# Fetching the experts' token rows by indirect DMA in place of gather products, in a two-layer decoder step

## The chip, the cores and the metric

One Trainium2 chip, one core. The metric is the device time of one execution in microseconds (us), as the median of the runs. The engines have short names in the profile: PE is TensorE, DVE is VectorE, ACT is ScalarE, POOL is GpSimd, SP is SyncE. DMAs issued from SP's queue and from POOL's queue run on the same 16 DMA engines.

## What is computed

One inference step over 320 tokens (256 prompt tokens, 8 sequences of 8 sample tokens, 1024 channels) through two layers. Layer 0 ends in a dense SwiGLU, layer 1 in eight SwiGLU experts of which each token uses two. All is float32. The change is in the experts:

```python
probs = softmax(h @ w_router)
top_v, top_i = top_k(probs, 2)
combine = one_hot(top_i) * (top_v / sum(top_v))      # summed over the two: (tokens, 8)
for e in range(8):
    y += combine[:, e:e+1] * (silu(h @ e_gate[e]) * (h @ e_up[e])) @ e_down[e]
```

with e_gate and e_up 1024 x 2816 and e_down 2816 x 1024 for each expert.

## The kernel before

Everything before the experts (modulation, projections, the two mixers, the dense SwiGLU, the norms) is untouched. The experts then run one after another; their 264 weight chunks of 1 MB come through a ring of four buffers. For each chunk SP issues a load (L553), ACT makes w_hi, the chunk rounded to float32r (L1582), DVE makes w_lo, the rest (L1892), and PE uses both (L778 to L780): each product is three, high by high, high by low and low by high. SP may load a buffer again when DVE has made its low part, ACT may write one of three w_hi buffers when PE has used it (w_used). The order of each engine's work is written out by hand.

An expert works on at most 128 of the 320 tokens in a round; only if one is chosen by more are there further rounds (at most three), in a loop around all eight experts. Here there is one round. The router's part (L1247 to L1283 on PE, L2353 to L2404 on DVE) finds which tokens an expert takes and gives each a slot, posm. mark_slots makes from it the slot matrix G, a 0/1 matrix of tokens by slots for each expert. G is used twice: token_map (L1370) makes from it the matrix that scatters an expert's outputs back, and fill (L1285) gathers an expert's input columns with it.

A fill makes a quarter of the gathered input of a pair of experts: for two of the eight channel blocks, five products (high and low rows of the tokens, tok_hi and tok_lo, as the stationary operand, 256 columns of G as the moving one, L1302), ten in all, into one bank. ACT copies the bank out as xg_hi (gathered, L1763) and DVE makes xg_lo from it (L2409). Pair 0 is filled before the first expert. The pairs 1 to 3 are filled while earlier experts run, two fills per expert in experts 0 to 5, in the blocks b = 3 and b = 4 of the six column blocks of an expert, always in bank 0. Experts 6 and 7 have no fill beside them.

turn (L1340) transposes an expert's activations, 128x128 float32 at a time, by products with the identity. POOL writes the states of layer 1 out, makes the last modulated residual (L692), and waits from then to the end of the experts (L697).

Of the kernel before, what the change touches and what calls it, by code (L numbers as in the profile page):

```python
# [5 lines left out]
ALU = mybir.AluOpType  # L6
# [20 lines left out]
def hybrid_trunk(nc, x_prompt, x_sample, state_hgrn, c_prompt, c_sample, w_ada, b_ada, w_in, w_out,  # L27
# [29 lines left out]
    NL = len(LEVELS) + 1  # L57
    DIAG, FINAL = 0, NL - 1
    assert TP == 2 * P and D == NFC * 0 + KD * P and DEPTH == 2 and DFF % CW == 0 and DS == 8

# [114 lines left out]
    with ExitStack() as ctx:  # L175
# [30 lines left out]
        low_rows = wide[0:TS, 0:CW]  # L206
        w_rt = sb("w_rt", [P, KD, NE])

        V_ADA, V_LN1W, V_LN1B, V_LN2W, V_LN2B = 0, NM, NM + KD, NM + 2 * KD, NM + 3 * KD
# [43 lines left out]
        with ExitStack() as c2:  # L253
# [30 lines left out]
            fmv = sb("fmv", [P, NT, 4], c=c2)  # L284
            rounds_i = sb("rounds_i", [P, 1], I32, c=c2)
            with ExitStack() as c4:
                hf = sb("hf", [P, KD, T], c=c4)
                behind_hf = sb("behind_hf", [P, SLOT], c=c4)
            with ExitStack() as c4:
                xg1 = [sb("xg1_hi", [P, KD, 2 * P], F32R, c=c4), sb("xg1_lo", [P, KD, 2 * P], F32R, c=c4)]  # L290
            dT_hi, dT_lo = ([a[:, 0:2 * T].rearrange("p (j t) -> p j t", t=T) for a in pair]
                            for pair in ((y_hi, tok_hi[:, 0, :]), (y_lo, tok_hi[:, 1, :])))
# [111 lines left out]
        d_added = signal("d_added", KD)  # L404
        rt_mm = signal("rt_mm")
        rt_row = signal("rt_row")
        rt_T = signal("rt_T")
# [3 lines left out]
        sel_ready = signal("sel_ready")  # L411
        pos_mm = signal("pos_mm")
        rounds_ready = signal("rounds_ready")
# [4 lines left out]
        y_half = signal("y_half")  # L418
        NF = KD // 2
        gx_mm = signal("gx_mm", NE // 2 * NF)  # L420
        xg_hi_ready = signal("xg_hi_ready", NE // 2 * NF)
# [177 lines left out]
        def _(pool):  # L599
# [41 lines left out]
            link(pool.memset(eps[:, 0:1], LN_EPS))  # L641
            link(pool.memset(eps[:, 2:3], 32.0 * 32.0 * LN_EPS))
            pool.memset(eps[:, 1:2], RMS_EPS).then_inc(consts.sem, 1)
            for l in range(DEPTH):
# [46 lines left out]
            for kk in range(KD):  # L691
                last = pool.tensor_scalar(xT[:, kk, :], xT[:, kk, :], lnA[:, DEPTH - 1, kk:kk + 1],  # L692
                                          lnA[:, DEPTH - 1, KD + kk:KD + kk + 1], ALU.mult, ALU.add)
            last.then_inc(x_ready.sem, 1)
            pool.wait_ge(rounds_ready.sem, 1)
            rounds = pool.value_load(rounds_i[0:1, 0:1], min_val=1, max_val=NT)
            pool.wait_ge(GT_mm.sem, rounds * NE)  # L697
            link(pool.tensor_tensor(ln_rows[:, 0, 0:1], eps[:, 0:1], eps[:, 1:2], ALU.add))
# [44 lines left out]
        def scatter_bank(e, m):  # L743

            return (5, 7, 3, 4, 6)[m % 5] if e == NE - 1 else 0

        def gather_bank(p, f):

            return (0, 7, 3, 4)[f] if p == 0 else 0
# [24 lines left out]
        def _(pe):  # L774
# [487 lines left out]
            last.then_inc(rt_T.sem, 1)  # L1262

            def places():

                pe.wait_ge(sel_ready.sem, 1)
# [10 lines left out]
                last.then_inc(pos_mm.sem, 1)  # L1277

# [6 lines left out]
            def fill(rd, p, f):  # L1285

                if p == 0:
                    if f % 2 == 0:
                        pe.wait_ge(h2_lo.sem, NT * (f // 2 + 1))
                elif f % 2 == 0:  # L1290
                    pe.wait_ge(GT_read.sem, GT_read.at(rd, 2 * p - 2 + f // 2))
                    pe.wait_ge(wsl_ready.sem, wsl_ready.at(rd, 2 * p - 2 + f // 2))
                    if p == 1 and f == 0:
                        pe.wait_ge(G_ready.sem, G_ready.at(rd, 1))
                else:
                    pe.wait_ge(xg_lo_ready.sem, xg_lo_ready.at(rd, NF * p + f - 1))
                b = bank[gather_bank(p, f)]
                for j in range(2):
                    kk = 2 * f + j
# [70 lines left out]
            def token_map(rd, e):  # L1370
# [3 lines left out]
                if e == 0:  # L1374
                    pe.wait_ge(spread_ready.sem, 2)
                for t, t0, n in VTILES:
                    last = pe.matmul(bank[0][:, MW * t + P - n:MW * (t + 1)], G[0:n, t, e, :], spread[0:n, t, P - n:MW],
                                     start=True, stop=True)
# [97 lines left out]
        def _(act):  # L1476
# [267 lines left out]
            tokens_high(0)  # L1744
            act.wait_ge(rt_mm.sem, 1)
            act.activation(lgT[:], bank[5][0:NE, 0:T], ACT.Copy).then_inc(rt_row.sem, 1)
# [14 lines left out]
            def gathered(rd, p, f):  # L1761
                act.wait_ge(gx_mm.sem, gx_mm.at(rd, NF * p + f))
                act.activation(xg_hi[p % 2][:, 2 * f:2 * f + 2, :].rearrange("p k s -> p (k s)"),  # L1763
                               bank[gather_bank(p, f)][:, :], ACT.Copy).then_inc(xg_hi_ready.sem, 1)
# [102 lines left out]
        def _(dve):  # L1867
# [487 lines left out]
            tokens_low(1)  # L2355
            dve.wait_ge(rt_T.sem, 1)
            link(dve.tensor_copy(lg[:, 0], bank[5][:, 384:384 + NT * NE].rearrange("p (t e) -> p t e", e=NE)))
# [11 lines left out]
            link(dve.tensor_reduce(lg[:, 2], cmp[:, 0], AX.X, ALU.add))  # L2369
            dve.tensor_scalar(sel, lg[:, 2], TOP_K - 0.5, None, ALU.is_lt).then_inc(sel_ready.sem, 1)  # L2370
# [4 lines left out]
            dve.wait_ge(sel_ready.sem, 1)  # L2375
            dve.wait_ge(pos_mm.sem, 1)
            link(dve.tensor_reduce(cnt[:, 8:9], bank[6][:, NT * NE:(NT + 1) * NE], AX.X, ALU.max))
# [7 lines left out]
            def mark_slots(p):  # L2385
# [4 lines left out]
                if p in (0, NE // 2 - 1):  # L2390
# [227 lines left out]
```

## Time and profile before

| | |
|---|---|
| median of 3 runs | 1507.49 us (1507.24 to 1508.51) |
| span of the profiled execution | 1506.1 us |
| PE busy | 1455.2 us, 97% |
| DVE busy | 1165.4 us, 77% |
| ACT busy | 908.0 us, 60% |
| POOL busy | 47.0 us, 3% |
| DMA | 419.36 MB, mean 278 GB/s |

One execution was profiled; its times are in us from the span's start. A matmul's duration includes its way through the array, and matmuls overlap: what one costs in a stream is read from the distance of their starts or from the chain, not from the duration. The experts run from about 684 us to about 1480 us.

### The profile page before, as it was taken

How to read it: one execution, taken by the hardware profiler on the slowest of the kernel's cores; microseconds unless marked ns; L12 is line 12 of the kernel's file. 1: busy time of each engine (PE TensorE's matmuls, PEld its weight loads, DVE VectorE, ACT ScalarE, POOL GpSimd, SP SyncE). 2: the span in 40 equal slices, each digit the busy share in tenths (PEclk: the TensorE clock that was granted, in tenths of full speed). 3: DMA queues.
4: the chain of work that ended last, by engine and by line, in shares of the span. 5: the costliest groups of instructions: out<-in, count | busy, mean ns of one | idle time of the engine just before them, and what ended most of it. 6: DMA issues, size and time to landing. Idle time of an engine off the chain costs nothing.

```text
span 1506.1 us, 24755 instructions
## 1 busy us (share of the span) xinstructions
PE 1455.2 (97%) x9760; PEld 1266.9 (84%) x9760; DVE 1165.4 (77%) x1243; ACT 908.0 (60%) x867; POOL 47.0 (3%) x84
## 2 busy tenths in 40 slices
PE   5999999999999999989999999999999999999995
PEld 4899889999998999867888888888878888888874
DVE  2456877665577668869889889898898888988988
ACT  2647455332334765656777776776767767777774
POOL 3000000000000100010000000000000000000000
PEclk9999999999999999999999999999999999999998
DMA  9995397634544744465999999999999999999997
GB/s 332 355 332 154 87 329 239 229 124 164 168 140 169 224 134 150 150 222 196 351 351 348 330 369 337 343 357 333 351 339 330 367 336 342 356 347 363 345 368 276
DMA packets 219335, 419.36 MB, mean 278 GB/s; under 512 B 7967, under 2 KB 79817, under 8 KB 219222
## 3 DMA queue, kind: packets, MB, share of 16 engines
q1 hardware_dynamic: 215670, 405.46, 77.3%
q0 software_dynamic: 3552, 12.33, 2.7%
q8 instruction: 79, 1.29, 0.3%
q14 instruction: 34, 0.28, 0.0%
HBM read 410.94 MB, written 6.82 MB: 277 GB/s over the span
## 4 chain that ended last, share of the span: by engine, by line
PE 78%; DVE 7%; ACT 2%; issue 2%; DMA 1%; DVEq 0%; ACTq 0%
PE bank L778 16%; PE bank L780 16%; PE bank L779 16%; PE bank L781 7%; PE bank L783 7%; PE bank L782 7%; PE bank L927 1%; PE bank L1340 1%; PE bank L1302 1%; DVE w_lo L1892 1%; PE bank L800 1%; ACT w_hi L1494 1%; DVE w_lo L1883 1%; DMA ff_spare<-in_w_ada_dram 1%; PE bank L1395 1%
## 5 line engine op out<-in xcount | busy, mean ns | idle before, releaser
L1892 DVE TENSOR_TENSOR w_lo<-raw_ring,w_hi 128x2048 fp32r<-128x2048 f32 x261 | 597.4, 2290 | 95.9 <-ACT w_hi L1582 95.3
L1582 ACT ACTIVATE w_hi<-raw_ring 128x2048 fp32r<-128x2048 f32 x262 | 502.9, 1919 | 231.6 <-PE bank L780 221.6
L778 PE MATMUL bank<-w_hi,xg_hi 128*128 128x512 f32 (+1 forms) x768 | 293.3, 382 | 2.6 <-DVE xg_lo L2409 1.3
L780 PE MATMUL bank<-w_hi,xg_lo 128*128 128x512 f32 (+1 forms) x768 | 288.9, 376 | 0.0
L779 PE MATMUL bank<-w_lo,xg_hi 128*128 128x512 f32 (+1 forms) x768 | 288.8, 376 | 0.0
L781 PE MATMUL bank<-act_hi,w_hi 128*128 128x320 f32 x720 | 227.0, 315 | 7.1 <-DVE act_lo L1947 6.5
L782 PE MATMUL bank<-act_lo,w_hi 128*128 128x320 f32 x720 | 222.7, 309 | 0.0
L783 PE MATMUL bank<-act_hi,w_lo 128*128 128x320 f32 x720 | 222.6, 309 | 0.0
L1883 DVE TENSOR_TENSOR w_lo<-raw_ring,w_hi 128x2048 fp32r<-128x2048 f32 x65 | 148.6, 2287 | 66.2 <-ACT w_hi L1494 66.1
L780 PEld LDWEIGHTS bank<-w_hi,xg_lo 128*128 128x128 f32 x768 | 144.3, 188 | 29.2
L778 PEld LDWEIGHTS bank<-w_hi,xg_hi 128*128 128x128 f32 x768 | 144.4, 188 | 28.7 <-DVE xg_lo L2409 2.0
L779 PEld LDWEIGHTS bank<-w_lo,xg_hi 128*128 128x128 f32 x768 | 144.5, 188 | 25.0
L1494 ACT ACTIVATE w_hi<-raw_ring 128x2048 fp32r<-128x2048 f32 x65 | 123.8, 1904 | 55.4 <-PE bank L783 54.3
L781 PEld LDWEIGHTS bank<-act_hi,w_hi 128*128 128x128 f32 x720 | 135.8, 189 | 16.8 <-issue 7.0
L778 PE MATMUL bank<-w_hi,aT_hi 128*128 128x512 f32 x352 | 140.5, 399 | 0.0
L779 PE MATMUL bank<-w_lo,aT_hi 128*128 128x512 f32 x352 | 139.5, 396 | 0.0
L780 PE MATMUL bank<-w_hi,aT_lo 128*128 128x512 f32 x352 | 139.5, 396 | 0.0
L782 PEld LDWEIGHTS bank<-act_lo,w_hi 128*128 128x128 f32 x720 | 135.9, 189 | 0.2
L783 PEld LDWEIGHTS bank<-act_hi,w_lo 128*128 128x128 f32 x720 | 135.7, 188 | 0.0
L780 PEld LDWEIGHTS bank<-w_hi,aT_lo 128*128 128x128 f32 x352 | 66.3, 188 | 16.1
L778 PEld LDWEIGHTS bank<-w_hi,aT_hi 128*128 128x128 f32 x352 | 66.3, 188 | 15.8 <-DVE w_lo L1892 0.4
L779 PEld LDWEIGHTS bank<-w_lo,aT_hi 128*128 128x128 f32 x352 | 66.3, 188 | 14.9
(379 smaller groups left out, 1862.3 us busy)
## 6 DMA issues: line engine op xcount, KB each, us to landing
raw_ring<-in_e_up_dram SPq DMA_DIRECT2D x89, 1024.0 KB, 5.3
raw_ring<-in_e_gate_dram SPq DMA_DIRECT2D x88, 1024.0 KB, 5.2
raw_ring<-in_e_down_dram SPq DMA_DIRECT2D x88, 1024.0 KB, 5.1
raw_ring<-in_w_ada_dram SPq DMA_DIRECT2D x24, 1024.0 KB, 8.3
raw_ring<-in_w_in_dram SPq DMA_DIRECT2D x24, 1024.0 KB, 7.0
raw_ring<-in_w_ff_gate_dram SPq DMA_DIRECT2D x11, 1024.0 KB, 5.7
raw_ring<-in_w_ff_up_dram SPq DMA_DIRECT2D x11, 1024.0 KB, 5.4
raw_ring<-in_w_ff_down_dram SPq DMA_DIRECT2D x11, 1024.0 KB, 4.9
```

Of the source, the lines that this page charges most:

```text
L778: pe.matmul(out, xh, wh, start=start, stop=False)
L779: pe.matmul(out, xh, wl, start=False, stop=False)
L780: return pe.matmul(out, xl, wh, start=False, stop=stop)
L781: pe.matmul(out, wh, xh, start=start, stop=False)
L782: pe.matmul(out, wh, xl, start=False, stop=False)
L783: return pe.matmul(out, wl, xh, start=False, stop=stop)
L800: last = pe.matmul(b[32 * g:32 * g + 32, 0:P], cT[:, KD // 2 * half + kk, :], w[:, kk, g * P:(g + 1) * P], start=(half == 0 and kk == 0), ...
L927: last = pe.matmul(score_rows(i, t)[:, h, :], Z[:, h, t0:t0 + n], Z[:, h, t0:t0 + n], start=True, stop=True)
L1494: act.activation(w_hi[:, i % SPL, :], slot, ACT.Copy).then_inc(hi_ready.sem, 1)
L1582: act.activation(w_hi[:, (NSPLIT + i) % SPL, :], moe_raw(i % NR), ACT.Copy).then_inc(hi_ready.sem, 1)
L1883: dve.tensor_tensor(w_lo[:, i % SPL, :], raw_slot(landed["w", i][0]), w_hi[:, i % SPL, :].bitcast(F32), ALU.subtract).then_inc(lo_ready.se ...
L1892: dve.tensor_tensor(w_lo[:, r, :], moe_raw(i % NR), w_hi[:, r, :].bitcast(F32), ALU.subtract).then_inc(lo_ready.sem, 1)
```

## The change

Experts 2 to 7 no longer use G for their inputs. POOL writes the tokens, high and low part added up by an accumulating DMA, into a table h_rows in device memory, one row of 4 KB per token. DVE works out for each token the two places (expert and slot) that it takes (slot_places), POOL scatters the token numbers there by six indirect DMAs, and reads the list back as slot_token. For each of the experts 2 to 7 an indirect DMA then fetches 128 rows into one buffer, xrow, when the transpositions of the expert before have read it. A fill of these pairs is four transpositions of xrow into bank 0: half the channels of one expert, in place of a quarter of the channels of two. ACT and DVE take the same 512 columns from the bank and write them to a strided part of xg_hi and xg_lo. Several signals are merged, and PE's wait for the slot marks of the later pairs moves from the first fill to token_map of expert 2. Experts 0 and 1 are gathered as before.

```diff
+        xrow_in = signal("xrow_in", ROUND_IO)
+        xrow_free = signal("xrow_free")
...
+            link(pool.iota(token_id[:], pattern=[[P, NT]], base=0, channel_multiplier=1))
+            link(pool.memset(no_token[:], 0))
+            link(pool.memset(slot_token[:], 0))
+            pool.dma_start(slot_tokens.rearrange("(p c) n -> p (c n)", p=P),
+                           slot_token[:].rearrange("p r e -> p (r e)")).then_inc(token_io.sem, 16)
...
+            pool.wait_ge(h2_hi.sem, 2 * NT)
+            pool.dma_start(h_rows[0:TP].rearrange("(t p) d -> p t d", p=P), tok_hi[:, 0:2, :].bitcast(F32)).then_inc(token_io.sem, 16)
+            pool.dma_start(h_rows[TP:T], tok_hi[0:TS, 2, :].bitcast(F32)).then_inc(token_io.sem, 16)
+            pool.wait_ge(token_io.sem, 16 * 3)
+            pool.wait_ge(h2_lo.sem, 2 * NT)
+            pool.dma_start(h_rows[0:TP].rearrange("(t p) d -> p t d", p=P), tok_lo[:].bitcast(F32),
+                           accum_op=ALU.add).then_inc(token_io.sem, 16)
+            pool.dma_start(h_rows[TP:T], tok_hi[TS:P, 2, :].bitcast(F32), accum_op=ALU.add).then_inc(token_io.sem, 16)
+            pool.wait_ge(router_dve.sem, router_dve.at(0, PLACED))
+            for j in range(2):
+                for t, _, n in VTILES:
+                    pool.indirect_dma_start(slot_tokens, bass.IndirectOffsetOnAxis(ap=place[0:n, j, t:t + 1], axis=0),
+                                            token_id[0:n, t:t + 1], None).then_inc(token_io.sem, 16)
+            pool.wait_ge(token_io.sem, 16 * (5 + 2 * NT))
+            pool.dma_start(slot_token[:].rearrange("p r e -> p (r e)"),
+                           slot_tokens.rearrange("(c p) n -> p (c n)", p=P),
+                           allow_slow_non_contiguous=True).then_inc(token_io.sem, 16)
...
+            with pool.Fori(0, rounds) as rd:
+                for e in range(2, NE):
+                    if e == 2:
+                        pool.wait_ge(lo_ready.sem, rd * NR + (NSPLIT + RAW + EARLY))
+                    else:
+                        pool.wait_ge(gx_mm.sem, gx_mm.at(rd, 2 * (e - 1) + 1))
+                    pool.sem_inc(xrow_free.sem, 1)
+                    pool.wait_ge(token_io.sem, 16 * (6 + 2 * NT))
+                    pool.indirect_dma_start(xrow[:], None, h_rows,
+                                            bass.IndirectOffsetOnAxis(ap=slot_token[:, 0, e:e + 1], axis=0)).then_inc(xrow_in.sem, 16)
...
                 elif f % 2 == 0:
                     pe.wait_ge(GT_read.sem, GT_read.at(rd, 2 * p - 2 + f // 2))
                     pe.wait_ge(wsl_ready.sem, wsl_ready.at(rd, 2 * p - 2 + f // 2))
-                    if p == 1 and f == 0:
-                        pe.wait_ge(G_ready.sem, G_ready.at(rd, 1))
...
                 b = bank[gather_bank(p, f)]
+                if p:
+                    if f % 2 == 0:
+                        pe.wait_ge(xrow_in.sem, rd * ROUND_IO + 16 * (2 * p + f // 2 - 1))
+                    for j in range(4):
+                        kk = 4 * (f % 2) + j
+                        last = pe.transpose(b[:, j * P:(j + 1) * P], xrow[:, kk * P:(kk + 1) * P], ident[:])
+                    last.then_inc(gx_mm.sem, 1)
+                    return
...
                 if e == 0:
                     pe.wait_ge(spread_ready.sem, 2)
+                if e == 2:
+                    pe.wait_ge(G_ready.sem, G_ready.at(rd, 1))
...
+                if p:
+                    act.activation(expert_half(xg_hi[p % 2], f), bank[0].rearrange("p (k s) -> p k s", s=P),
+                                   ACT.Copy).then_inc(xg_hi_ready.sem, 1)
+                    return
...
+            def slot_places():
+
+                base_e = cmp[:, 1, 0, 0, :].unsqueeze(1).to_broadcast([P, NT, NE])
+                link(dve.tensor_scalar(cmp[:, 1, 0, 0, :], col_iota[:, 0:NE], float(P), None, ALU.mult))
+                link(dve.tensor_scalar(lg[:, 0], posm, P - 0.5, float((NE - 1) * P), ALU.is_ge, ALU.mult))
+                link(dve.tensor_scalar(lg[:, 1], posm, 2 * P - 0.5, float((NE - 1) * P), ALU.is_ge, ALU.mult))
+                link(dve.tensor_tensor(lg[:, 0], lg[:, 0], lg[:, 1], ALU.add))
+                link(dve.tensor_tensor(lg[:, 0], lg[:, 0], posm, ALU.add))
+                link(dve.tensor_tensor(lg[:, 0], lg[:, 0], base_e, ALU.add))
+                link(dve.tensor_tensor(lg[:, 0], lg[:, 0], sel, ALU.mult))
+                link(dve.tensor_reduce(red[:, 5, :], lg[:, 0], AX.X, ALU.max))
+                link(dve.tensor_reduce(red[:, 6, :], lg[:, 0], AX.X, ALU.add))
+                link(dve.tensor_tensor(red[:, 6, :], red[:, 6, :], red[:, 5, :], ALU.subtract))
+                dve.tensor_copy(place[:], red[:, 5:7, :]).then_inc(router_dve.sem, 1)
+
+            slot_places()
...
+                if p:
+                    dve.tensor_tensor(expert_half(xg_lo[p % 2], f), bank[0].rearrange("p (k s) -> p k s", s=P),
+                                      expert_half(xg_hi[p % 2], f).bitcast(F32), ALU.subtract).then_inc(xg_lo_ready.sem, 1)
+                    return
```

link makes DVE wait for the operation before it goes on. slot_places stands behind the operation that ends the router's weights (L2403) and ahead of the loop over the rounds.

## Rows read from the trace of the kernel before

**Rows 1.** The page, busy tenths in 40 slices of the span: PE and DMA.

```profile
PE   5999999999999999989999999999999999999995
...
DMA  9995397634544744465999999999999999999997
```

**Rows 2.** Windows: start:end, length, busy us by engine (instructions), clock, DMA, GB/s.

```profile
700.00:1480.00 780.00, 778.02 (x3712) 641.13 (x3713) 684.72 (x471) 551.65 (x394) 1.93 (x3) 1.00 0.97 342
...
780.00:800.00 20.00, 20.00 (x89) 16.15 (x88) 17.02 (x10) 15.17 (x12) 0.00 (x0) 1.00 1.02 372
```

**Rows 3.** Waits, 700 to 1480 us: waiting engine, line, releaser: us, times, longest.

```profile
ACT w_hi L1582 <- PE bank L780: 218.5, 241, 2.1
...
ACT w_hi L1582 <- DMA raw_ring<-in_e_up_dram: 3.4, 4, 1.4
...
PEld bank L778 <- DVE w_lo L1892: 2.2, 3, 0.9
```

**Rows 4.** Chain of work, 730 to 760 us: start, us, what.

```profile
732.59 0.44 PE bank L1340 x4
...
735.83 1.20 PE bank L1302 x10
```

**Rows 5.** Groups by line and form, 700 to 1480 us: busy us, mean ns.

```profile
L1340 PE MATMUL bank<-ident,aa 128*128 128x128 f32 x176 | 27.1, 272 | 0.2 <-DVE aa L2426 0.2
...
L1302 PE MATMUL bank<-G,tok_hi 128*128 128x256 f32 x72 | 14.5, 283 | 0.0
...
L1302 PE MATMUL bank<-G,tok_lo 128*128 128x256 f32 x48 | 9.7, 283 | 0.0
```

**Rows 6.** Timeline of DVE at the experts' start: start us, us, line, operation.

```profile
678.78 0.18 DVE L2397 TENSOR_TENSOR lg<-lg,red 128x24 f32<-128x24 f32 x1
...
680.07 0.18 DVE L2403 TENSOR_TENSOR spread<-lg,spread 128x24 fp32r<-128x24 f32 x1
...
681.20 2.29 DVE L1892 TENSOR_TENSOR w_lo<-ahead_sil,w_hi 128x2048 fp32r<-128x2048 f32 x1 [0.93 <-issue]
683.52 1.88 DVE L2409 TENSOR_TENSOR xg_lo<-bank,xg_hi 128x512 fp32r<-128x512 f32 x3
```

**Rows 7.** Timeline of PE at the experts' start.

```profile
683.59 0.28 PE L1302 MATMUL bank<-G,tok_hi 128*128 128x256 f32 x1
684.87 0.50 PE L778 MATMUL bank<-w_hi,xg_hi 128*128 128x512 f32 x1 [1.00 <-DVE xg_lo L2409]
```

**Rows 8.** Windows around two gaps of PE: granted clock is third from the end.

```profile
142.50:145.40 2.90, 0.45 (x4) 0.21 (x2) 2.90 (x4) 1.72 (x2) 0.00 (x0) 0.96 0.10 19
145.40:148.60 3.20, 3.20 (x15) 3.20 (x16) 1.25 (x2) 1.90 (x2) 0.00 (x0) 0.50 1.06 351
...
495.00:497.00 2.00, 0.10 (x1) 0.00 (x0) 2.00 (x2) 0.00 (x0) 2.00 (x3) 1.00 0.27 74
497.00:500.40 3.40, 3.40 (x23) 3.40 (x24) 2.15 (x1) 1.18 (x3) 1.63 (x2) 1.00 0.89 240
```

**Rows 9.** ACT's last high rows (timeline); POOL's transfers by line, landing under each.

```profile
676.43 0.60 ACT L1545 ACTIVATE tok_hi<-bank 128x512 fp32r<-128x512 f32 x1 [1.31 <-PE bank L1243]
...
L682 POOL DMA_DIRECT2D out_dram<-st x4: 887/894/910, 195.9 to 632.0; - x4
...
DMA to landing us min/median/max: 3.8/5.3/9.0
...
L699 POOL DMA_DIRECT2D ln_rows<-in_ln_w_dram x1: 631/631/631, 1428.8 to 1428.8; - x1
...
DMA to landing us min/median/max: 6.5/6.5/6.5
```

**Rows 10.** DMA, 1428 to 1440 us; chain, from 1180 us; waits, 700 to 760 us.

```profile
DMA packets 1648, 4.65 MB, mean 387 GB/s; under 512 B 80, under 2 KB 80, under 8 KB 1647
...
1453.24 7.42 DMA raw_ring<-in_e_down_dram
...
ACT w_hi L1582 <- DMA raw_ring<-in_e_gate_dram: 2.1, 1, 2.1
```

More of the change, by code:

```diff
@@ L58, in hybrid_trunk @@
     DIAG, FINAL = 0, NL - 1
+    MAX_ROUNDS = NT
     assert TP == 2 * P and D == NFC * 0 + KD * P and DEPTH == 2 and DFF % CW == 0 and DS == 8
@@ L207, in hybrid_trunk @@
         w_rt = sb("w_rt", [P, KD, NE])
+        slot_token = sb("slot_token", [P, MAX_ROUNDS, NE], I32)
+        no_token = sb("no_token", [P, NE], I32)
+        token_id = sb("token_id", [P, NT], I32)
+        h_rows = nc.dram_tensor("h_rows", [T, D], F32, kind="Internal").ap()
+        slot_tokens = nc.dram_tensor("slot_tokens", [MAX_ROUNDS * NE * P, 1], I32, kind="Internal").ap()
         V_ADA, V_LN1W, V_LN1B, V_LN2W, V_LN2B = 0, NM, NM + KD, NM + 2 * KD, NM + 3 * KD
@@ L285, in hybrid_trunk @@
             rounds_i = sb("rounds_i", [P, 1], I32, c=c2)
+            place = sb("place", [P, 2, NT], I32, c=c2)
             with ExitStack() as c4:
@@ L290, in hybrid_trunk @@
                 xg1 = [sb("xg1_hi", [P, KD, 2 * P], F32R, c=c4), sb("xg1_lo", [P, KD, 2 * P], F32R, c=c4)]
+                xrow = sb("xrow", [P, D], c=c4)
             dT_hi, dT_lo = ([a[:, 0:2 * T].rearrange("p (j t) -> p j t", t=T) for a in pair]
@@ L405, in hybrid_trunk @@
         rt_mm = signal("rt_mm")
+        ROUTED, ROWS_TURNED, COUNTED = range(3)
         rt_row = signal("rt_row")
-        rt_T = signal("rt_T")
         spread_ready = signal("spread_ready", 2)
@@ L410, in hybrid_trunk @@
         rt_exp = signal("rt_exp")
-        sel_ready = signal("sel_ready")
-        pos_mm = signal("pos_mm")
+        router_dve = signal("router_dve")
+        CHOSEN, PLACED = range(2)
         rounds_ready = signal("rounds_ready")
@@ L419, in hybrid_trunk @@
         NF = KD // 2
+        token_io = signal("token_io")
+        ROUND_IO = 16 * (NE - 2)
+        xrow_in = signal("xrow_in", ROUND_IO)
+        xrow_free = signal("xrow_free")
         gx_mm = signal("gx_mm", NE // 2 * NF)
@@ L695, in _ @@
+            pool.dma_start(slot_token[:].rearrange("p r e -> p (r e)"),
+                           slot_tokens.rearrange("(c p) n -> p (c n)", p=P),
+                           allow_slow_non_contiguous=True).then_inc(token_io.sem, 16)
             pool.wait_ge(rounds_ready.sem, 1)
             rounds = pool.value_load(rounds_i[0:1, 0:1], min_val=1, max_val=NT)
+            with pool.Fori(0, rounds) as rd:
[8 more added lines that the diff above has]
+                                            bass.IndirectOffsetOnAxis(ap=slot_token[:, 0, e:e + 1], axis=0)).then_inc(xrow_in.sem, 16)
+                pool.wait_ge(xrow_in.sem, rd * ROUND_IO + 16 * (NE - 2))
+                for r in range(1, MAX_ROUNDS):
+                    pool.tensor_tensor(slot_token[:, r - 1, :], slot_token[:, r, :], no_token[:],
+                                       ALU.add).then_inc(xrow_free.sem, 1)
+                    pool.wait_ge(xrow_free.sem, rd * (NE - 2 + MAX_ROUNDS - 1) + (NE - 2 + r))
@@ L745, in scatter_bank, with expert_half @@
             return (5, 7, 3, 4, 6)[m % 5] if e == NE - 1 else 0
+        def expert_half(xg, f):
+            return xg[:, 4 * (f % 2):4 * (f % 2) + 4, f // 2 * P:(f // 2 + 1) * P]
         def gather_bank(p, f):
@@ L1261, in _ @@
                                      start=True, stop=True)
-            last.then_inc(rt_T.sem, 1)
+            last.then_inc(rt_mm.sem, 1)
             def places():
-                pe.wait_ge(sel_ready.sem, 1)
+                pe.wait_ge(router_dve.sem, router_dve.at(0, CHOSEN))
                 pe.wait_ge(consts.sem, 3 + DEPTH)
@@ L1276, in places @@
                                      start=(t == 0), stop=(t == NT - 1))
-                last.then_inc(pos_mm.sem, 1)
+                last.then_inc(rt_mm.sem, 1)
             turn_tokens(2)
@@ L1744, in _ @@
             tokens_high(0)
-            act.wait_ge(rt_mm.sem, 1)
+            act.wait_ge(rt_mm.sem, rt_mm.at(0, ROUTED))
             act.activation(lgT[:], bank[5][0:NE, 0:T], ACT.Copy).then_inc(rt_row.sem, 1)
@@ L2355, in _ @@
             tokens_low(1)
-            dve.wait_ge(rt_T.sem, 1)
+            dve.wait_ge(rt_mm.sem, rt_mm.at(0, ROWS_TURNED))
             link(dve.tensor_copy(lg[:, 0], bank[5][:, 384:384 + NT * NE].rearrange("p (t e) -> p t e", e=NE)))
@@ L2369, in _ @@
             link(dve.tensor_reduce(lg[:, 2], cmp[:, 0], AX.X, ALU.add))
[L2370 removed]
+            dve.tensor_scalar(sel, lg[:, 2], TOP_K - 0.5, None, ALU.is_lt).then_inc(router_dve.sem, 1)
             tokens_low(2)
@@ L2374, in _ @@
             link(dve.reciprocal(red[:, 2, :], red[:, 1, :]))
-            dve.wait_ge(sel_ready.sem, 1)
-            dve.wait_ge(pos_mm.sem, 1)
+            dve.wait_ge(router_dve.sem, router_dve.at(0, CHOSEN))
+            dve.wait_ge(rt_mm.sem, rt_mm.at(0, COUNTED))
             link(dve.tensor_reduce(cnt[:, 8:9], bank[6][:, NT * NE:(NT + 1) * NE], AX.X, ALU.max))
```

## The prediction

> **What bounds the kernel now.** I began with the slices of the page: from slice 19 on, TensorE (PE) and the DMA engines both stand at nines [rows 1]. These are the eight experts, 700 to 1480 us. The reader has to decide which of the two sets the pace, because the change takes work from the one and adds work to the other. Over that stretch PE is busy for 778.02 of 780 us at full clock, DVE for 684.72, ACT for 551.65, and the DMA moves 342 GB/s [rows 2]. The table of waits settles the order: ACT, which makes the high part of each weight chunk, waits 218.5 us for PE to free a buffer and only 3.4 us (and two entries like it) for a load; PE's longest entry is 2.2 us on its weight loads [rows 3]. So loads land ahead of need, ACT and DVE follow PE, and PE is the bound: its issue time taken away is time taken from the span, as long as the loads keep up. They have room for that: 20 us of the stage ran at 372 GB/s [rows 2], and 12 us with a POOL load among them at 387 GB/s [rows 10].
>
> The profiled execution has a span of 1506.1 us; the median of the runs is 1507.49, so 1.4 us lie around the span. I work in differences and set them on 1507.5.
>
> **Removed from PE.** A fill of experts 2 to 7 is ten products of 256 columns (L1302); there are 12 such fills (72 + 48 = 120 products in the stage) [rows 5]. Their mean duration, 283 ns, is pipelined and can't be added up; the chain gives the time that one fill takes: 1.20 us for ten [rows 4]. 12 x 1.20 = 14.4 us.
>
> **Added to PE.** A fill becomes four 128x128 transpositions of float32. The kernel has this form already in turn (L1340), and four of them take 0.44 us in the same chain [rows 4]: 12 x 0.44 = 5.3 us. The upper bound for new ones is four that don't overlap, at the 272 ns that one lasts [rows 5], 1.1 us per fill; I take 0.44, which is the same operation on the same engine. Gain on PE: 14.4 - 5.3 = **9.1 us** (bounds 1.2 to 9.1). The two evacuations of a fill (ACT's high part, DVE's low part) keep their number and their 512 columns; only the target gets strided. The added waits of PE on xrow_in stand ahead of transpositions whose rows, for experts 3 to 7, are asked for some 100 us earlier. The wait on G_ready that moves from the fill to the token map of expert 2 is on marks that DVE makes during expert 0; I cost it at nothing.
>
> **Added to DVE, on the path.** slot_places is eleven small operations, put between the weights of the router and the first chunk's low part. In the router such linked operations on 24 columns follow each other at (680.07 - 678.78) / 6 = 0.215 us [rows 6]: 11 x 0.215 = 2.4 us. Nothing hides them: DVE then makes the first chunk's low part (681.20, 2.29 us) and the first xg_lo (683.52), and PE's first expert product at 684.87 had idled 1.00 us for just that [rows 6, 7]. After 700 us PE never idles long enough to win this back. Cost **2.4 us**; lower bound 1.4 if the 0.93 us of issue ahead of 681.20 overlaps, upper 2.8.
>
> **TensorE's clock.** PE ends the fills of experts 0 and 1 at 683.87 and would now wait some 3.4 us instead of 1.00 [rows 7]. What the trace shows of such gaps: in 142.50 to 145.40 PE worked 0.45 of 2.90 us and the next 3.2 us were granted 0.50; in 495 to 497 it worked 0.10 of 2.00 and the clock stayed at 1.00 [rows 8]. 3.4 us is nearer to the first. A stretch of 3.2 us at 1.2 GHz instead of 2.4 GHz loses half of it: **1.6 us** (bounds 0 and 3.4, two such stretches and a little).
>
> **Added to POOL and to the DMA.** Before the experts POOL now issues two copies of the high rows, two accumulating ones of the low rows, six scatters of token numbers and one read of 3072 separate numbers; then six gathers of 0.52 MB. POOL has nothing else there. On SP's queue nothing moves, but all share the DMA engines. Two questions follow.
>
> First, is expert 2's gather in time? The high rows are complete at 677.03 [rows 9]. The trace has no indirect, accumulating or 4-byte transfer from POOL; the nearest rows are the state stores (1024 runs of 512 bytes): 0.89 us to issue, 3.8 to 9.0 us to land, median 5.3 [rows 9]. At medians: copies 1.8 + 5.3 to 684, accumulations 1.8, scatters 6 x 0.9 = 5.4 and 5.3 to land, 697; the read 0.9 + 5.3 to 703; the gather 0.9 + 6.5 (the nearest row is a 512 KB load that landed in 6.5 us beside the weights [rows 9]) to 710. With the slowest landing each time, and three times 9.0 us for the read of three times as many runs, it is 739. The first fill is at 735.83 [rows 4], after the change at about 739.5. So in time, by 29 us at medians and by nothing at the upper ends. Cost taken: 0.
>
> Second, what do the added bytes take from the weight loads? 0.52 MB at 387 GB/s are 1.35 us per gather, 8.1 us for six if nothing hid them; the lower end is 0. The nearest row is in the trace: at 1428 us POOL loads 1.05 MB into the same stage, and the chain then goes over a weight load of 7.42 us at 1453 [rows 10]; all that PE lost in 780 us is 2.0 us [rows 2], so a gather costs 1.0 us at most where there is no room. In experts 1 to 5 I see room, since ACT hardly waits for loads there. Expert 0 is short of it: ACT waited 2.1 us for one load between 700 and 760 [rows 10]. I take **1.0 us**, for the first gather and the read ahead of it.
>
> **Sum.** 1507.5 - 9.1 + 2.4 + 1.6 + 1.0 = **1503.4 us**. It is a small gain, and half of what PE saves is given back before the first fill.
>
> **The rivals.**
> 1. The loads become the bound. 267 MB and 3.1 MB more in 771 us are 350 GB/s on average, under the 372 seen; against this stands that PE without its long fills gives the loads fewer pauses to catch up. If each gather costs its full 1.35 us: 1503.4 - 1.0 + 8.1 = 1510.5; partly, 1505 to 1510. No change. Chance 0.15.
> 2. The start costs double: two stretches of low clock and DVE's operations at the upper end, 1503.4 + 1.8 + 0.4 = 1505.6, with 1 or 2 us more where the accumulating copies meet the first weight loads. No change. Chance 0.13.
> 3. POOL's chain is late, and this is the slower side. Seven of its steps before the first fill are indirect (six scatters, one gather) and were costed by a plain store. They have 29 us: from 0.9 + 29/7 = 5.0 us each the first fill waits, and from about 6.1 us each (7.7 us of stall) the kernel is slower than before by over 0.2%. At 8 us each it is 7 x 7.1 - 29 = 21 us of stall, 1524. For it: DVE is packed in these very microseconds [rows 6]. Against it: a POOL load issued beside a busy DVE at 1428.8 took 631 ns to issue [rows 9]. Chance 0.10. A page bears on this rival: the Trainium skill, "SBUF — State Buffer", section "Who interferes with whom", says that a DVE instruction with two SBUF inputs and a GpSimd instruction that reads SBUF share an interface, and that the later one is blocked until the first ends. By it each indirect step could wait for a 2.29 us low part, 3.2 us in place of 0.9, and the gather would land at 726, still ahead of 739; the sum stays, and the rival comes nearer. No row of the trace shows an indirect transfer beside such an instruction.
> 4. The change doesn't shorten PE: transpositions from xrow don't overlap and a fill costs 1.1 us. Then only 1.2 us is won and the time is 1503.4 + 7.9 = 1511.3, slower. The chain's 0.44 speaks against it. Chance 0.04.
>
> **How the numbers follow.** The forecast keeps 0.58. A measurement of this kernel tells about 0.2%, 3 us, from no change, so faster means under 1504.5 and slower over 1510.5. Faster is the forecast, 0.58; within 0.2% are rivals 1 and 2, 0.28; slower are rivals 3 and 4, 0.14. The low end is the full gain with DVE's cost at its lower bound and no other: 1507.5 - 9.1 + 1.4 = 1499.8, and 1499.5 with the scatter of the runs. The high end takes in rivals 1 and 2 but for the worst of 1 and leaves 3 and 4 out: 1509.5. Most of the chance lies on one side, so there is one range.
>
> **What would show it.** Right: on the line of the transpositions four matmuls per fill at 0.44 us in the chain, 12 times; PE's first expert product some 2.4 us later than 684.87, with a granted clock of 0.50 close behind it; a period of the experts 0 to 5 shorter by 1.5 us; experts 6 and 7 unchanged. Wrong: PE idle at the first fill of expert 2 until a POOL gather lands (rival 3); ACT waiting for weight loads by several us more than now (rival 1); a fill of over 1 us (rival 4). The sum is wrong in its start terms if the first expert product comes less than 1.4 or more than 4 us later.

## The result and the profile after

| | before | after |
|---|---|---|
| median, runs side by side | 1507.75 us | 1498.67 us (1498.22 to 1502.26, 4 runs) |
| ratio to before | | 0.9941, 95% interval 0.9929 to 0.9952 |
| span of the profiled execution | 1506.1 us | 1500.5 us |

The change makes the kernel 9 us faster. The profiled execution of after is the longest of its four (1502.26 us), so its trace shows 3.6 us that the median doesn't have.

First the stage of the experts. The windows of after answer to [rows 2]; the columns are the same.

```profile
692.00:700.00 8.00, 7.62 (x34) 6.00 (x33) 7.34 (x5) 5.94 (x5) 7.09 (x4) 1.00 1.14 222
700.00:720.00 20.00, 15.93 (x70) 12.27 (x69) 12.41 (x14) 10.10 (x7) 3.43 (x3) 0.99 0.96 186
...
722.00:726.00 4.00, 4.00 (x11) 3.05 (x10) 3.41 (x6) 1.39 (x2) 2.19 (x1) 0.50 1.00 342
...
700.00:1480.00 780.00, 771.77 (x3680) 639.72 (x3680) 690.43 (x482) 556.61 (x398) 14.98 (x14) 1.00 0.99 352
```

Before, PE was busy for all of 700 to 720 us; now it loses 4.1 of these 20 us, where the DMA engines are busy for 0.96 of the time and yet move 186 GB/s, where the stage as a whole has 352. The table of waits from 700 to 1480 us, beside [rows 3]:

```profile
ACT w_hi L1643 <- PE bank L833: 180.7, 219, 2.2
...
ACT w_hi L1643 <- DMA raw_ring<-in_e_gate_dram: 13.4, 13, 2.6
ACT w_hi L1643 <- DMA raw_ring<-in_e_up_dram: 12.9, 12, 1.8
...
ACT w_hi L1643 <- DMA raw_ring<-in_e_down_dram: 10.7, 6, 5.7
PEld bank L831 <- DVE w_lo L1957: 8.2, 6, 5.5
```

ACT's waits for PE fell from 218.5 to 180.7 us, those for loads rose from 9.3 to 37.0 us. PE is still the bound, but the loads have come close. The start of the experts, DVE and then PE, beside [rows 6, 7]:

```profile
682.59 0.17 DVE L2474 TENSOR_SCALAR cmp<-col_iota 128x8 f32<-128x8 f32 x1
...
684.71 0.17 DVE L2484 CAST place<-red 128x6 int32<-128x6 f32 x1
...
685.84 2.29 DVE L1957 TENSOR_TENSOR w_lo<-ahead_sil,w_hi 128x2048 fp32r<-128x2048 f32 x1 [0.95 <-issue]
```

```profile
686.92 0.28 PE L1361 MATMUL bank<-G,tok_hi 128*128 128x256 f32 x1
689.50 0.50 PE L831 MATMUL bank<-w_hi,xg_hi 128*128 128x512 f32 x1 [2.30 <-DVE xg_lo L2495]
```

slot_places takes 2.2 us and stands on the path, as forecast. Now a fill: the timeline of PE before, and of PE after.

```profile
836.24 0.40 PE L1302 MATMUL bank<-G,tok_hi 128*128 128x256 f32 x2
...
837.43 0.39 PE L778 MATMUL bank<-w_hi,xg_hi 128*128 128x512 f32 x1
```

```profile
845.91 0.60 PE L1354 MATMUL bank<-ident,xrow 128*128 128x128 f32 x4
846.26 0.47 PE L831 MATMUL bank<-w_hi,xg_hi 128*128 128x512 f32 x1
```

From the first product of the fill to the next product of the expert it is 1.19 us before and 0.35 after. All twelve fills are like this one.

So far the trace shows what was forecast, and a stall at 700 us that was not. But the periods of the experts don't fit. They are counted here from the start of every 33rd w_lo on DVE (expert 0 from PE's first product), in us:

```
expert               0       1       2       3       4       5       6
before            95.64  100.46  100.15  100.17  101.49  100.46   97.79
after            101.32   97.58   98.16   98.12   98.11   97.00   97.27
```

Expert 1 is 2.9 us shorter and expert 5 is 3.5, where two fills can give 1.7. Something else became faster. It is seen in the timeline of PE if one takes a run of products of one kind without a gap and divides by their number. Before, expert 4, 35 distances from the first line to the last:

```profile
1139.14 0.39 PE L778 MATMUL bank<-w_hi,xg_hi 128*128 128x512 f32 x1
...
1147.33 0.39 PE L780 MATMUL bank<-w_hi,xg_lo 128*128 128x512 f32 x1
```

After, 34 distances in expert 2 (xg of the odd pair, the first two lines) and 34 in expert 4 (xg of the even pair, the last two):

```profile
944.21 0.40 PE L832 MATMUL bank<-w_lo,xg_hi 128*128 128x512 f32 x1
...
952.13 0.39 PE L833 MATMUL bank<-w_hi,xg_lo 128*128 128x512 f32 x1
...
1141.02 0.39 PE L832 MATMUL bank<-w_lo,xg_hi 128*128 128x512 f32 x1
...
1148.74 0.39 PE L833 MATMUL bank<-w_hi,xg_lo 128*128 128x512 f32 x1
```

```
                     w_hi, w_lo   xg even pairs, aT   xg odd pairs
before                  128             224                96
after                   128             128                32
```

The distance is 227 where stationary and moving tile have the same remainder. That gave two theories. **A:** the place of the tiles sets the pace of the products, and the change gained by it. **B:** the pace follows from what the change does (transpositions, transfers). And for the stall: **S**, the small transfers, against **M**, the accumulating copies, or the gathers.

### The profile page after: what moved, and what is told of

The parts are those of the page before. It is cut to its first block, busy times and chain, and to the rows that moved or that the text cites. A ratio compares the mean times of both kernels' runs of the same rounds, so it can differ in the third digit from the quotient of the medians.

```text
span 1500.5 us, 24670 instructions
## 1 busy us (share of the span) xinstructions
PE 1442.0 (96%) x9688; PEld 1261.6 (84%) x9688; DVE 1167.2 (78%) x1254; ACT 908.1 (61%) x867; POOL 73.7 (5%) x107
## 4 chain that ended last, share of the span: by engine, by line
PE 74%; DVE 8%; DMA 4%; ACT 3%; issue 2%; DVEq 0%; ACTq 0%
PE bank L831 14%; PE bank L833 14%; PE bank L832 14%; PE bank L834 7%; PE bank L835 7%; PE bank L836 7%; DVE w_lo L1957 2%; DMA raw_ring<-in_e_up_dram 2%; DMA raw_ring<-in_e_down_dram 1%; PE bank L980 1%; PE bank L1399 1%; ACT w_hi L1643 1%; PE bank L853 1%; ACT w_hi L1555 1%; DVE w_lo L1948 1%
```

## The experiments

Each ratio is to the kernel before, run beside it; its medians there lie between 1508.8 and 1509.3 us.

### The shift alone

```diff
         w_rt = sb("w_rt", [P, KD, NE])
+        pad = sb("pad", [P, 8])
```

> The kernel before with one unused tile of 32 bytes per partition put behind w_rt, so that every tile behind it (xg_hi, xg_lo, aT, GT, act_hi among them) starts 32 bytes later and at a multiple of 64 bytes; nothing else changes. In the kernel before these tiles start at 32 over a multiple of 64, and its 128x512 products of the experts follow each other at 234 ns; in the changed kernel the first xg and aT start at a multiple of 64 and the distance is 227 ns. Theory A (the place of the stationary operand sets the distance): 227 ns in all eight experts, about 396 products x 8 experts x 7 ns = 22 us less work for PE, of which part is lost to waits for loads: 1488 to 1495 us. Rival B (the distance fell because of what the change does, its transpositions or its transfers): 234 ns and 1507.5 us. Rival C (any shift, since the tiles land otherwise among each other): the same as A here.

```diff
+        pad = sb("pad", [P, 16])
```

> The kernel before with an unused tile of 64 bytes at the same place: everything behind it moves too, but keeps its 32 over a multiple of 64. Theory A: no change, 234 ns and 1507.5 us. Rival B: no change either. Rival C (any shift helps): as with 32 bytes, 1488 to 1495 us.

With 32 bytes 1502.15 us, ratio 0.9956 (0.9943 to 0.9969); with 64 bytes 1509.18, ratio 1.0002 (0.9993 to 1.0010). One unused tile makes the kernel before 6.6 us faster, with nothing else changed; B falls as the only cause, and C with it. The gain is at most half of what A forecast, and the reason is in the places: 32 bytes put xg of the odd pairs at 128 over a multiple of 256, but xg of the even pairs and aT at 0. The timeline of PE, 35 distances in expert 1 (even) and 35 in expert 2 (odd):

```profile
837.31 0.39 PE L779 MATMUL bank<-w_hi,xg_hi 128*128 128x512 f32 x1
...
845.44 0.39 PE L781 MATMUL bank<-w_hi,xg_lo 128*128 128x512 f32 x1
...
936.83 0.39 PE L779 MATMUL bank<-w_hi,xg_hi 128*128 128x512 f32 x1
...
944.79 0.40 PE L781 MATMUL bank<-w_hi,xg_lo 128*128 128x512 f32 x1
```

232.3 ns in expert 1, 227.4 in expert 2. So a multiple of 64 is not the rule that I had expected it to be.

### The change without the shift

Unused tiles of 32 bytes behind w_rt and behind place put xg, aT and act_hi back to 32 over a multiple of 64.

```diff
         w_rt = sb("w_rt", [P, KD, NE])
+        pad = sb("pad", [P, 8])
...
             place = sb("place", [P, 2, NT], I32, c=c2)
+            pad2 = sb("pad2", [P, 8], c=c2)
```

> The changed kernel with 32 unused bytes behind w_rt and 32 behind place, so that all its xg, aT and act_hi tiles again start at 32 over a multiple of 64, as in the kernel before. This is the change without the shift. Theory A: 234 ns in all experts; the time is what the prediction's steps and the stall in expert 0 make of it: 1507.5 - 9.1 + 2.4 + some 5 to 9 us of late weight loads = 1505 to 1510 us, so most of the gain is gone. Rival B: 227 ns in the even pairs, 231 in the odd ones, and 1498.7 us as the changed kernel.

1508.82 us, ratio 0.9999 (0.9989 to 1.0009): all distances are at 233 ns, and the change brings nothing that can be told. All that it gains as measured comes from where its new tiles happen to push the others. This run, not the changed kernel, is the one that the prediction's sum describes.

### What the chain of transfers costs

```diff
-            link(pool.memset(slot_token[:], 0))
+            link(pool.iota(slot_token[:], pattern=[[0, MAX_ROUNDS], [0, NE]], base=0, channel_multiplier=1))
...
-            pool.dma_start(h_rows[0:TP]..., tok_lo[:].bitcast(F32), accum_op=ALU.add)...
-            pool.dma_start(h_rows[TP:T], tok_hi[TS:P, 2, :].bitcast(F32), accum_op=ALU.add)...
...
-            for j in range(2):
-                for t, _, n in VTILES:
-                    pool.indirect_dma_start(slot_tokens, ...)
...
-            pool.dma_start(slot_token[:]..., slot_tokens..., allow_slow_non_contiguous=True)
```

> The same, without the two accumulating copies, the six scatters and the reading back of the list: slot_token is filled by an iota with the partition's number, so each gather fetches the first 128 rows of the table, and the tokens' low parts are missing in it. (So experts 2 to 7 work on other tokens than they should; the number of instructions on PE, ACT and DVE, and the six gathers of 0.52 MB, stay.) It tells what the small transfers cost. If they are the cause of the late weight loads in expert 0: the stall between 700 and 730 us is gone, and the time is 5 to 9 us under the kernel with them, 1499 to 1502 us by theory A. If the late loads come from the first gather or from something else: no change against the kernel with them.

1500.60 us, ratio 0.9945 (0.9930 to 0.9959), on the same chip as the run with them at 1508.82: these transfers together cost 8.2 us. In three further runs one part of it was put back at a time: the accumulating copies, the scatters with the reading back, and the reading back alone.

> The changed kernel at the old places of the tiles, with the two accumulating copies but without the six scatters and the reading back; the list is the partition's number, so experts 2 to 7 work on the first 128 tokens each. It and the next run split the 8.2 us that accumulations, scatters and reading back cost together (1508.8 against 1500.6 us). Theory S (the scatters and the reading back of 4-byte pieces hold up the weight loads): 1500 to 1502 us, no load of over 10 us in expert 0. Theory M (the accumulating copies, whose packets took 328 ns in place of 165, hold them up): 1507 to 1509 us.

> The same with the six scatters and the reading back, without the two accumulating copies (so experts 2 to 7 get the tokens' high parts alone, the right ones). Theory S: 1507 to 1509 us, and the loads issued during the scatters land after more than 10 us. Theory M: 1500 to 1502 us. Both parts alike: 1504 to 1505 us in both runs.

> The changed kernel at the old places, without accumulations and scatters, but with the reading back of 3072 numbers of 4 bytes (into a tile that nobody uses; the list is the partition's number, so experts 2 to 7 work on the first 128 tokens' high parts). It splits what the scatters and the reading back cost together. If the scatters alone hold up the loads: 1500 to 1501 us, as without both. If the reading back does: 1504 to 1506 us.

| on the old places | us | ratio to before |
|---|---|---|
| none of them | 1500.60 | 0.9945 (0.9930 to 0.9959) |
| accumulating copies | 1499.78 | 0.9937 (0.9924 to 0.9950) |
| reading back, issued ahead of the loads | 1500.77 | 0.9941 (0.9929 to 0.9953) |
| scatters and reading back | 1505.43 | 0.9979 (0.9970 to 0.9989) |
| all | 1508.82 | 0.9999 (0.9989 to 1.0009) |

The copies cost nothing that can be measured, nor does the reading back as it was run alone; the six scatters with the reading back do, some 5 us by the ratios, and 3 us more beside the copies. The reading back alone is no test of its place in the change. It was issued at 684.85 us and had landed before the next weight load, at 691.48; in the changed kernel it is issued at 714.85, among the loads. What it costs there was not measured. That the scatters hold up loads without it is seen in the run without copies (timelines of POOL with the reading back alone, then of SP and POOL without copies, and the landing of the two loads in the SP line):

```profile
684.85 1.45 POOL L719 DMA_DIRECT2D cmp<-slot_tokens  x1 [4.59 <-DVE place L2477]
```

```profile
692.79 3.64 SPq L567 DMA_DIRECT2D raw_ring<-in_e_down_dram  x2
...
712.25 1.48 POOL L725 DMA_DIRECT2D slot_token<-slot_tokens  x1 [12.58 <-DMA slot_tokens<-token_id,place]
...
raw_ring<-in_e_down_dram SPq DMA_DIRECT2D x2, 1024.0 KB, 15.6
```

These two loads were issued at 692.79 and 696.06 and had landed, after 15.3 and 15.9 us, when the reading back was issued. What the scatters do is seen in the DMA view, 692 to 716 us: under "issues" each weight load with its median time to landing in us. Before, after, and with the scatters but no copies:

```profile
raw_ring<-in_e_gate_dram SPq DMA_DIRECT2D x2, 1024.0 KB, 5.3
```

```profile
DMA packets 1512, 3.99 MB, mean 166 GB/s; under 512 B 268, under 2 KB 268, under 8 KB 1512
...
raw_ring<-in_e_down_dram SPq DMA_DIRECT2D x2, 1024.0 KB, 16.9
raw_ring<-in_e_gate_dram SPq DMA_DIRECT2D x2, 1024.0 KB, 18.5
```

```profile
q0 software_dynamic: 128, 0.00, 0.4%
...
raw_ring<-in_e_gate_dram SPq DMA_DIRECT2D x2, 1024.0 KB, 14.9
```

With the copies alone such a load took 5.7 us, and 5.0 where the reading back had landed ahead of it. The 128 packets of POOL's queue in this stretch (q0) hold the DMA engines for 0.4% of their time, and the loads of another queue land three times later. So the cost is not in the bytes, nor in the time that these packets are booked with. The Trainium skill, "DMA: Bandwidth & Descriptors", section "Specifications", says that transfers under 512 bytes are done by reading, changing and writing. No run here used scatters of larger pieces, so none shows whether that is the reason; why the loads wait stays open. In the changed kernel the late landing becomes PE's stall; the chain of waits:

```profile
697.27 19.83 DMA raw_ring<-in_e_down_dram
...
721.46 10.24 DMA raw_ring<-in_e_up_dram
```

### The start

```diff
+            def slot_places():
...
+                dve.tensor_copy(red[:, 7, :], red[:, 6, :])
+
+            slot_places()
```

> The kernel before with slot_places on DVE in its place in the changed kernel, its results used by nobody, no tile moved. It prices the start term alone, which the prediction put at 2.4 us for DVE and 1.6 us for TensorE's clock: 4 us slower, a ratio of 1.0027. If the clock does not fall behind the longer gap: 2.2 us, 1.0015. If the gap is won back later: no change.

1512.04 us, ratio 1.0019 (1.0009 to 1.0029): 2.9 us, between 1.4 and 4.4. The forecast of 4 and that without the clock both lie inside. The trace has the step that was forecast, in the timeline of PE and in a window:

```profile
686.81 0.50 PE L778 MATMUL bank<-w_hi,xg_hi 128*128 128x512 f32 x1 [3.08 <-DVE xg_lo L2426]
```

```profile
688.00:691.40 3.40, 3.40 (x10) 2.61 (x9) 3.40 (x3) 0.03 (x1) 0.00 (x0) 0.50 0.19 25
```

### Which places

Two unused tiles of 160 and 128 bytes put xg and aT at 128 over a multiple of 256, as the weights; a further one ahead of raw_ring then moves everything, the weights too, to a multiple of 256.

```diff
+        pad0 = sb("pad0", [P, 32])              # second run only
         raw = sb("raw_ring", [P, RAW, SLOT])
...
         w_rt = sb("w_rt", [P, KD, NE])
+        pad = sb("pad", [P, 40])
...
             rounds_i = sb("rounds_i", [P, 1], I32, c=c2)
+            pad2 = sb("pad2", [P, 32], c=c2)
```

> The kernel before with two unused tiles (160 and 128 bytes) that put xg of both pairs, aT and all between at 128 over a multiple of 256 bytes, where the weight tiles lie too. So far the distance of the 512-column products was 227 ns where the stationary tile lay at 128 over a multiple of 256, 232 ns at 0 and at 32 or 96 less clear 232 to 235 ns. Theory A: 227 ns for xg and aT in all experts; by the periods of experts 6 and 7 (0.5 to 1.4 us less by aT, 0.8 to 1.0 by xg) 1.3 to 2.4 us per expert, 1489 to 1498 us; below that range nothing, since the loads come near their bound. If the remainder doesn't matter and 32 bytes were luck: 1502 us as with the first shift, or 1508.

> The kernel before with its tiles as in the run with 128 over a multiple of 256, and then every tile from raw_ring on moved by another 128 bytes: now w_hi, w_lo, xg and aT all start at a multiple of 256. Before, xg and aT at 0 with the weights at 128 gave 232 ns. Theory A1 (what counts is that the stationary and the moving tile have the same remainder): 227 ns and 1495 us. Theory A2 (what counts is the stationary tile's own place): 232 ns and 1501 to 1503 us.

1495.19 us, ratio 0.9905 (0.9891 to 0.9919), and 1493.26 us, ratio 0.9895 (0.9881 to 0.9909). A1 holds: it is the difference of the two places that counts. Stationary tile at 0 gives 232.3 ns with the weights at 128 and 227.4 with the weights at 0 (35 distances, expert 2 of the second run):

```profile
933.28 0.40 PE L781 MATMUL bank<-w_hi,xg_hi 128*128 128x512 f32 x1
...
941.24 0.39 PE L783 MATMUL bank<-w_hi,xg_lo 128*128 128x512 f32 x1
```

All distances of the runs by that difference (stationary less moving, over a multiple of 256), as the mean of runs of 20 and more:

```
difference   0     32     96    128    160    224
ns        227-228  233    234   232    233    233
```

In the changed kernel 96 bytes behind place bring the odd pairs to difference 0 as well.

```diff
             place = sb("place", [P, 2, NT], I32, c=c2)
+            pad2 = sb("pad2", [P, 24], c=c2)
```

> The changed kernel with 96 unused bytes behind place, so that xg of the odd pairs lies at 128 over a multiple of 256 as well; all else as in the changed kernel. Theory A: 227 ns in place of 232 for their 264 products in each of four experts, 5 us less work for PE; half of it or less is kept if the loads bound it now (ACT waited 37 us for them): 1494 to 1498 us. Rival: no change, 1498.7 us.

1499.17 us, ratio 0.9937 (0.9920 to 0.9954): no gain over the changed kernel that can be told, and 4 us more than the kernel before with its tiles at difference 0, which ran beside it (0.9905). All products are at 227 ns, and experts 1 to 6 take 582.3 us together, in place of 589.5 in the kernel before with the same places. But expert 0 takes 102.7 us, in place of 93.9: the scatters are still there. ACT's waits for loads are 46.8 us, but only in expert 0 do they reach PE: it loses 6.0 of 90 us at 700 to 790, and 2.5 of 690 behind that, where the kernel before had lost 2.0.

```profile
ACT w_hi L1644 <- DMA raw_ring<-in_e_gate_dram: 23.4, 19, 3.8
ACT w_hi L1644 <- DMA raw_ring<-in_e_up_dram: 13.9, 13, 2.0
...
700.00:790.00 90.00, 84.04 (x390) 69.12 (x389) 73.76 (x58) 59.79 (x43) 4.35 (x4) 0.96 1.00 330
790.00:1480.00 690.00, 687.46 (x3315) 574.07 (x3313) 620.68 (x439) 500.54 (x359) 8.02 (x9) 1.00 1.00 358
```

### A version without the scatters

PE makes the list: products of G with a column of token numbers, 18 in all in expert 0, which DVE copies to slot_token. slot_places, scatters and reading back are gone; the tiles are at difference 0.

```diff
+            def token_list(rd, k):
...
+                for e in (range(4, NE) if k else range(2, 4)):
+                    for t, t0, n in VTILES:
+                        last = pe.matmul(bank[0][:, NE * e:NE * (e + 1)], G[0:n, t, e, :].bitcast(F32), token_id[0:n, t, :],
+                                         start=(t == 0), stop=(t == NT - 1))
...
+            def list_out(rd, k):
...
+                dve.tensor_copy(slot_token[:, es], bank[0][:, 0:NE * NE]...)
```

> The changed kernel with the list of tokens made on PE: 18 products of G with a column of token numbers in expert 0, one copy of the result by DVE for each of two groups; no slot_places, no scatters, no reading back. Copies, accumulations and gathers stay. Tiles at 128 over a multiple of 256 bytes. If the 4-byte transfers were what the change lost, the stall in expert 0 is gone and the start is 2.2 us earlier: from the 1495.2 us of the kernel before with tiles at these places, 8 to 10 us less by what the change saved without its small transfers (1508.8 to 1500.6 us) and without slot_places, 1485 to 1489 us. If at this pace the loads are the bound (ACT waited 47 us for them in the aligned changed kernel): 1490 to 1495 us.

1492.34 us, ratio 0.9892 (0.9878 to 0.9907). It beats both kernels, but the kernel before with its tiles at difference 0 has 0.9895 and 0.9905: no difference that can be told. The timeline of PE and a window show where some of the missing time is:

```profile
702.73 1.68 PE L1435 MATMUL bank<-token_id,G 128*128 128x8 f32 x12
```

```profile
705.00:708.20 3.20, 3.20 (x9) 2.55 (x8) 2.25 (x3) 0.00 (x0) 0.05 (x1) 0.50 0.35 68
```

The first six products (two records each in the trace) take 1.68 us, and 3.2 us at half clock follow. With float32r in place of float32 (the numbers of the list come out changed, so experts 2 to 7 work on other rows; the work is the same in amount):

```diff
-        token_id = sb("token_id", [P, NT, NE])
+        token_id = sb("token_id", [P, NT, NE], F32R)
...
-  G[0:n, t, e, :].bitcast(F32), token_id[0:n, t, :]
+  G[0:n, t, e, :], token_id[0:n, t, :]
```

> As the kernel with the list on PE, but its 18 products in float32r (the token numbers, up to 319, are whole numbers) in place of float32. In the trace of the float32 list six of them took 1.68 us, 0.28 each, 5 us for 18, with 3.4 us of half clock behind. If that is what was lost: 18 products at 0.1 us or less, 3 to 5 us less, 1487 to 1489.5 us. If the loads are the bound: 1491 to 1493 us, and ACT's waits for loads take up what PE saves.

1491.86 us, ratio 0.9870 (0.9846 to 0.9894): inconclusive, as the interval overlaps that of float32. In its trace the first six products take 1.08 us, in place of 1.68 and not the 0.6 or less that was hoped for:

```profile
702.75 1.08 PE L1435 MATMUL bank<-token_id,G 128*128 128x8 f32 x6
```

Behind them, at 703.7 to 708.2 us, the clock is at 1.00, but a stretch of half clock lies at 688 to 690, where float32 had none. Expert 0 still takes 98.1 us. What bounds expert 0 there, the loads or the products, is not settled.

## Why the prediction was wrong

1503.4 us was forecast and 1498.67 measured, 0.8 us under the low end of the range. The direction came out right by luck. The work that PE was to save on the fills was saved, but late loads and the start took it back, and the 9 us measured come from tiles that moved. Point by point:

- **What bounds the kernel.** PE does, as forecast: its own pace moved the time in both directions.
- **A fill is worth 0.76 us.** It is 0.84 (1.19 less 0.35); the 0.44 of the chain holds the last transposition's way through the array, which the next product doesn't wait for. 10.1 us for twelve, in place of 9.1. The run without the chain against the run with slot_places alone gives 0.9945 less 1.0019, 11.2 us. With the tiles put back, experts 1 to 5 are 1.6 to 1.9 us shorter than before, where 1.5 was forecast: this step of the prediction holds.
- **DVE 2.4 us, clock 1.6 us.** 2.9 us together, measured alone. slot_places took 2.2. The stretch of half clock came where slot_places was put into the kernel before; there expert 0 takes 96.58 us in place of 95.64. In the traced execution of the changed kernel it did not come behind the first product. A stretch of half clock lies over the router in both traces, and in that of after it lasts longer (windows, before and after):

```profile
681.00:685.00 4.00, 3.00 (x25) 2.80 (x24) 3.77 (x4) 2.29 (x4) 0.00 (x0) 0.99 0.00 0
...
680.00:685.00 5.00, 5.00 (x26) 5.00 (x25) 4.27 (x21) 2.38 (x3) 1.05 (x2) 0.50 0.77 259
```

So the fills of pair 0 ran on until 687.20, PE idled 2.30 us and not 3.4, and the next half clock came around 722, behind the stall. The length of the gap alone does not decide: in the trace of the float32r list PE idled 2.29 us and half clock followed (0.50 at 688 to 690). The first expert product came 4.6 us later than before, past the 4 us that the prediction gave as a sign of wrong start terms; 1.9 us of them were there at 640 us already, ahead of the router.
- **"I take 1.0 us, for the first gather and the read ahead of it": the first step that failed.** With the scatters and the accumulating copies, which that term left out, it is 8.2 us, and the gather has no part in it. I priced the added transfers by bytes (1.35 us a gather) and asked of the chain only whether it is in time. It is: the first gather was issued at 723.81 and its fill came at 748. What the scatters cost is what they do to the loads of the other queue; the reading back may add to it. The six that I costed by plain stores (0.9 us to issue, 5.3 to land) show the difference themselves; their line in the trace of after:

```profile
L723 POOL DMA_INDIRECT slot_tokens<-token_id,place x6: 912/2055/2637, 689.6 to 701.3; - x6
...
DMA to landing us min/median/max: 10.2/12.8/14.1
```

- **The sum has no term for tiles that move: the second step that failed.** 1503.4 took the products that the change doesn't touch as unchanged, and "experts 6 and 7 unchanged" among the signs said so; expert 6 is 0.5 us shorter. The term is worth 8.8 us (0.9999 less 0.9941). A range that ends at the full gain of the terms named has no room for a term that isn't.
- **The sum again with the measured terms**, from 1507.5: fills -11.2, start +2.9, scatters and what runs with them +8.2, places -8.8, together 1498.6. That it closes proves nothing, since the -11.2 is the remainder between the other runs; with the 10.1 us counted in the trace it is 1499.7. The two missed terms nearly cancel each other (-0.6 where the prediction had +1.0). That the forecast came out so near is luck.
- **The rivals.** Rival 3 had the right transfers and the wrong victim: it is not PE's first fill that waits for them, but SP's loads. The Trainium skill, "SBUF — State Buffer", section "Who interferes with whom", was cited for it: by its rule the prediction's estimate was up to 3.2 us to issue an indirect step. The six took 0.91 to 2.64 us, beside 0.89 for the store [rows 9]; whether DVE held them no run tells. Rival 1, the loads as the bound, is seen in expert 0 alone: ACT's waits for loads are 37 us, and 46.8 with all tiles at difference 0, but from 790 to 1480 us PE is busy for 687.89 and 687.46 us, beside 688.02 before. Rival 2 did not occur (the start cost 2.9 us), nor rival 4 (a fill takes 0.35 us).

## What to carry to other kernels

A change that adds a tile moves the tiles behind it: compare the start-to-start distance of products that the change does not touch, and measure the change once more with padding that puts every tile back, before the gain is put down to the change. Ask of a small transfer not only when it lands but what it does to the other transfers in flight: six scatters of 4-byte numbers, with the copies and the reading back around them, cost 8 us by loads that landed after 13 to 18 us in place of 5. In this kernel two unused tiles bring more than the change does.

## What the runs showed of the hardware

- Products of 128x128 by 128x512 in float32r follow each other at 227 ns where stationary and moving tile start at the same remainder of 256 bytes in the partition, and at 232 to 234 ns at the five other differences that were run; the place of one alone does not decide. A remainder of 512 is not needed (in the changed kernel the two tiles lie 256 over a multiple of 512 apart, at 227 ns); one of 128 is not enough (232 ns). The mechanism is open. The Trainium skill, "SBUF — State Buffer", section "Who interferes with whom", gives the moving operand and the weight load a read port each, independent of one another; by the runs here the pace of the products still depends on how the places of the two tiles stand to each other, and the measurement decides.
- 4-byte scatters from POOL's queue delay 1 MB loads of SP's queue: without the accumulating copies these landed after 11 to 16 us (medians by tile, 692 to 716 us) in place of 5, at 0.4% of the DMA time booked to POOL's queue. Copies that accumulate 1.3 MB did not delay them so (5.7 to 6.5 us). What a read of 3072 single numbers does among loads was not run by itself.
